# State loads, result rows and the spread of dense units in a fused decoder layer

**Profile.** The page is one execution under the profiler, slowest core; times in us unless marked ns, Lnnn a source line. Parts: engine busy times, 40 slices in busy tenths (PEclk is TensorE's granted clock), DMA queues, the critical chain, the costliest instruction groups (busy, mean ns, idle before and its releaser), DMA issues.

```text
span 1721.4 us, 31229 instructions; the slowest of 8 cores (1700.4 to 1721.4 us)
## 1 busy us (share of the span) xinstructions
PE 1435.0 (83%) x9525; PEld 804.2 (47%) x9525; DVE 779.4 (45%) x1383; ACT 598.8 (35%) x1104; POOL 594.3 (35%) x1041
## 2 busy tenths in 40 slices
PE   3877735698999878898999877997899978799996
PEld 2546534344555443344555433554455533355442
DVE  3254445432566634413566354313565615443315
ACT  2542321245444313245444231336344403222204
POOL 2415422184654211474544101651344301333200
PEclk9998957899999989898999998998899989899998
DMA  8330046631543475523544657312344347644362
GB/s 171 65 74 2 8 107 181 130 67 30 94 94 74 98 143 136 111 50 59 96 74 75 150 107 166 68 28 47 56 75 75 75 86 155 143 80 94 68 107 72
DMA packets 39722, 154.51 MB, mean 90 GB/s; under 512 B 4147, under 2 KB 16152, under 8 KB 26719
## 3 DMA queue, kind: packets, MB, share of 16 engines
q0 software_dynamic: 18288, 112.81, 37.2%
q1 hardware_dynamic: 21279, 39.72, 7.2%
HBM read 250.54 MB, written 15.49 MB: 155 GB/s over the span
## 4 chain that ended last, share of the span: by engine, by line
PE 65%; DVE 8%; issue 8%; DMA 8%; ACT 6%; POOL 3%; SPq 1%; DVEq 1%; ACTq 0%; POOLq 0%
PE pb L956 17%; PE pb L989 8%; PE pb L652 7%; PE pb L732 6%; PE pb L970 6%; PE pb L1015 2%; PE pb L664 2%; DMA xt<-x_p 2%; PE pb L637 2%; PE pb L641 2%; PE pb L827 2%; PE pb L846 1%; DMA xt<-x_s 1%; PE pb L832 1%; PE pb L619 1%
## 5 line engine op out<-in xcount | busy, mean ns | idle before, releaser
L956 PE MATMUL pb<-hTf,wr 128*128 128x512 bf16 x1408 | 343.7, 390 | 4.0 <-DVE rowf L1580 2.3
L956 PEld LDWEIGHTS pb<-hTf,wr 128*128 128x128 bf16 x1408 | 135.2, 100 | 145.6 <-issue 20.5
L989 PE MATMUL pb<-wr,uniA 128*128 128x512 bf16 x704 | 165.1, 394 | 18.2 <-DVE xt L1598 9.9
L1819 POOL TENSOR_TENSOR dgf<-ident_b,fwT 128x384 bf16<-128x384 bf16 x176 | 142.0, 830 | 0.0
L732 PE MATMUL pb<-cbp,dgc 128*128 128x512 bf16 (+2 forms) x620 | 126.2, 340 | 15.0 <-POOL dgc L1741 14.0
L1628 POOL TENSOR_TENSOR small<-small,mhalf 128x1 f32<-128x1 f32 x51 | 28.3, 555 | 297.2 <-DVE small L1312 202.1
L1741 POOL TENSOR_TENSOR dgc<-ident_b,cwT 128x1024 bf16<-128x1024 bf16 x64 | 118.2, 1854 | 34.5 <-PE pb L734 20.0
L652 PE MATMUL pb<-hTa,wr 128*128 128x512 bf16 x512 | 125.3, 389 | 0.0
L989 PEld LDWEIGHTS pb<-wr,uniA 128*128 128x128 bf16 x704 | 70.1, 101 | 104.1 <-issue 31.2
L1246 ACT ACTIVATE sig<-pb,colsT 128x512 f32<-128x512 f32 x110 | 68.3, 622 | 92.1 <-PE pb L970 73.7
L1195 ACT ACTIVATE PTm<-pb 128x512 bf16<-128x512 f32 x102 | 60.8, 596 | 99.2 <-PE pb L827 99.1
(11 more groups left out here) (357 smaller groups left out, 2631.3 us busy)
## 6 DMA issues: line engine op xcount, KB each, us to landing
wr<-w_up POOLq DMA_DIRECT2D x44, 1024.0 KB, 8.4
wr<-w_in POOLq DMA_DIRECT2D x24, 1024.0 KB, 9.4
wr<-w_down POOLq DMA_DIRECT2D x16, 1024.0 KB, 8.4
xt<-x_p SPq DMA_DIRECT2D x17, 512.0 KB, 8.0
wr<-w_out POOLq DMA_DIRECT2D x8, 1024.0 KB, 8.5
wr<-w_pg POOLq DMA_DIRECT2D x8, 1024.0 KB, 8.2
y_p<-xt SPq DMA_DIRECT2D x15, 512.0 KB, 3.0
uniC<-x_p SPq DMA_DIRECT2D x13, 512.0 KB, 6.2
```

The costliest lines, as they stand in the source:

```text
L956: ins = pe.matmul(o[:, 0:c1 - c0], lhsT=wbuf(("wu", b, i))[:, kc, q * 128:(q + 1) * 128], rhs=htf(c0, c1)[:, kc, :], start=kc == 0, stop=k ...
L989: ins = pe.matmul(bank("down", b, h, t), lhsT=act_rows(t * 128, t * 128 + 128)[:, k0 + kk, :], rhs=wbuf(("wd", b, h, g))[:, kk, :], start= ...
L1819: ins = pool.tensor_tensor(out=dgf[ui][:, q, :, :], in0=ident_b[:].unsqueeze(1).to_broadcast([128, 3, 128]), in1=fw3[:, :, chunks[q]].unsq ...
```

**Timings so far.**

| what | value |
| --- | --- |
| median of 3 runs | 1726.06 us (1722.79 to 1726.48) |
| profiled execution | 1722.61 us, span of its slowest core 1721.4 us |
| spans of the 8 cores | 1700.4 to 1721.4 us |
| TensorE matmul busy | 1435.0 us (83%) |
| DVE, ACT, POOL busy | 779.4, 598.8, 594.3 us |
| DMA packets | 154.51 MB |

**Reference program.**

```python
def _layer(x, p, conf_buf, dn_buf, S, ffn_buf, ...):
    u = _rmsnorm(x, norm_mix_g) @ w_in
    c_val, c_gate, qkv, z, b_in, a_in = _split_cols(u)
    conf_out, conf_buf_new = _conformer_conv(c_val, c_gate, conf_buf, ...)   # GLU, causal conv of 31, LayerNorm, swish
    qkv_c, dn_buf_new = _causal_dwconv(qkv, dn_buf, dn_conv_w)               # causal conv of 4
    ...
    o, S_new = _gated_delta_chunked(q, k, v, g, beta, S)                     # chunked delta rule, state S per head
    o = _rmsnorm(o, dn_norm_g) * silu(z)
    x = x + concat([conf_out, o]) @ w_out
    up, ffn_buf_new = _causal_dwconv(_rmsnorm(x, norm_ffn_g) @ w_up, ffn_buf, ffn_conv_w, ffn_conv_b)
    gate, val = split(up, 2)
    x = x + (silu(gate) * val) @ w_down
    x = x + (p @ w_ple) * sigmoid(x @ w_ple_gate)
    return x, conf_buf_new, dn_buf_new, S_new, ffn_buf_new
y = _rmsnorm(x, norm_final_g)          # D_MODEL 1024, D_FF 2816, 4 heads of 128x128 state
# outputs: y of prompt and samples, and the new conv histories and states of both
```

**Modification.** The loads of the first two heads' states become a unit of their own (`s0in`) right behind the last `uh` unit; before, they were issued at `eg`, the step ahead of the states. The history rows of convolution inputs that the samples return (`hists`) move from steps behind the delta rule to places among the first block's convolution units. In the count by which dense units are spread, a state step now counts as three steps. The last `otail` of the later blocks comes behind four dense units that follow the last step. The final norm writes its result into `xa`, two row buffers in `uniC`, in turn, and the loads of the next block's rows wait for the norm (`y`) where they waited for the store (`y_out`); new waits guard `xa`.

```diff
@@ -110,7 +110,10 @@
 
 def beside_first(b):
 
-    out = [("z", b, c) for c in range(4)] + [("confhist", b)] + [("glu", b, k) for k in range(4)] + [("uh", b, c) for c in range(11)] + [("cconv", b, k, g) for k in range(4) for g in range(4)] + [("ln", b, piece, 0) for piece in range(5)]
+    out = [("z", b, c) for c in range(4)] + [("confhist", b)] + [("glu", b, k) for k in range(4)] + [("uh", b, c) for c in range(11)] + [("s0in", b)]
+    for k in range(4):
+        out += [("cconv", b, k, g) for g in range(4)] + [("hists", b, 0, 0) if k == 0 else ("hists", b, 1, k - 1)]
+    out += [("ln", b, piece, 0) for piece in range(5)]
     return [(mix_cols(u), [u]) for u in out] + [(40, us) for us in norm_units(b + 1)]
 
 
@@ -219,20 +222,27 @@
         if b == LASTP:
             steps += [[("histp", b, kind, g)] for kind in range(2) for g in range((1, 3)[kind])]
         if b == 0:
-            steps += [[("hists", b, kind, g)] for kind in range(2) for g in range((1, 3)[kind])]
             dense = beside_first(b)
         else:
             dense = ffn_units(b - 1, norm_units(b + 1) if b < LASTB else [])
+        if b:
+            steps.remove([("otail", b, nt - 1)])
         total = sum(cols for cols, us in dense)
-        put, done = 0, 0
+        put, done, passed = 0, 0, 0
+        whole = sum(3 if us[0][0] in ("statesv", "stateso") else 1 for us in steps)
         for n, us in enumerate(steps):
             for u in us:
                 yield u
-            while put < len(dense) and (done < total * (n + 1) / (len(steps) * (1.38 if b else 1.0)) or n == len(steps) - 1):
+            behind = 0
+            passed += 3 if us[0][0] in ("statesv", "stateso") else 1
+            while put < len(dense) and (done < total * passed / (whole * (1.38 if b else 1.0)) or n == len(steps) - 1):
                 for u in dense[put][1]:
                     yield u
                 done += dense[put][0]
                 put += 1
+                behind += n == len(steps) - 1
+                if b and behind == 4:
+                    yield ("otail", b, nt - 1)
         if b == 0:
             for t in range(1, nt):
                 yield ("xin", 0, t)
@@ -510,6 +520,10 @@
 
     def xrow(t):
         return xt[:, t, :] if t < 4 else x5
+
+    def yrow(t):
+
+        return xa[t % 2]
 
     def ptile(t):
         return ptile4[:, t, :] if t < 4 else ptx
@@ -1127,6 +1141,9 @@
             elif kind == "cconv":
                 k, g = u[2], u[3]
                 if g == 3:
+                    if k == 0 and b >= 2:
+                        for t in range(sum(BLOCKS[b - 2])):
+                            act.wait_ge(*done("y_out%d" % t, b - 2))
                     for r, (c0, c1) in enumerate(rngs(b)):
                         n = min(c1, L) - c0
                         if ns:
@@ -1613,7 +1630,15 @@
                 dve.wait_ge(*done("frst", b, t))
                 dve.wait_ge(*done("gfin", 0))
                 dve.wait_ge(*done("xple", b, t, 1))
-                dve.scalar_tensor_tensor(out=xrow(t), in0=xrow(t), scalar=sm[:, 3:4], in1=gfin_bc[:], op0=ALU.mult, op1=ALU.mult).then_inc(*sig("y", b, t))
+                if t >= 2:
+                    dve.wait_ge(*done("y_out%d" % (t - 2), b))
+                else:
+                    for tt in range(sum(BLOCKS[b + 2]) if b + 2 <= LASTB else 0):
+                        dve.wait_ge(*done("hb", b + 2, tt, "mix"))
+                    for q in range(4 if b < LASTB else 0):
+                        dve.wait_ge(*done("usave", b, 10, q))
+                    dve.wait_ge(*filled("fconv", b, 10, 3, last_range(b)))
+                dve.scalar_tensor_tensor(out=yrow(t), in0=xrow(t), scalar=sm[:, 3:4], in1=gfin_bc[:], op0=ALU.mult, op1=ALU.mult).then_inc(*sig("y", b, t))
             elif kind in ("histp", "hists"):
                 what, g = u[2], u[3]
                 ncol = (32, 4, 4)[what] if kind == "histp" else (128, 48, 32)[what]
@@ -1885,12 +1910,12 @@
                     sp.wait_ge(*filled("oi", 0, npt))
                     sp.wait_ge(*filled("s", 0, npt, 3, 3))
                 elif t < sum(BLOCKS[b - 1]):
-                    sp.wait_ge(*done("y_out%d" % t, b - 1))
+                    sp.wait_ge(*done("y", b - 1, t))
                 else:
                     sp.wait_ge(*filled("qkv", b, 15, last_range(b)))
                 rows = (first_tile(b) + t) * 128
                 sp.dma_start(out=xrow(t), in_=x_s if t >= npt else x_p[rows:rows + 128, :]).then_inc(*landed("x_in%d" % t, b))
-            elif kind == "eg":
+            elif kind == "s0in":
                 sp.wait_ge(*filled("uh", 10))
                 for h in range(2):
                     sp.dma_start(out=S0f[h], in_=st_S[:, h, :, :].rearrange("s k v -> k s v")).then_inc(*landed("S0f_in%d" % h, h))
@@ -1909,7 +1934,7 @@
                 t = u[2]
                 dst = y_s if t >= npt else y_p[(first_tile(b) + t) * 128:(first_tile(b) + t + 1) * 128, :]
                 sp.wait_ge(*done("y", b, t))
-                sp.dma_start(out=dst, in_=xrow(t)).then_inc(*landed("y_out%d" % t, b))
+                sp.dma_start(out=dst, in_=yrow(t)).then_inc(*landed("y_out%d" % t, b))
             elif kind == "histp":
                 what, g = u[2], u[3]
                 sp.wait_ge(*drained(kind, what, g))
```

**Effect.** Change in run time: -0.95%.

The changed kernel takes 1707.24 us (median) against 1724.88 us of the kernel before in the same comparison: ratio 0.9905, 95% interval 0.9885 to 0.9926, that is 16.4 us less (12.8 to 19.8). The ratio is taken from the executions in the faster of the chip's two states and is not the quotient of the medians. The forecast was 1681 us, 45 us less.

A forecast was written before the change was run, and what follows sets the result against it. TensorE was taken to bound most of the kernel, but not where the change acts. First block, boundaries and transpose came to 55 us together, counted as 45 because waits overlap: 1681 us, between 1657 and 1707.

The forecast's parts named there:

- The boundaries: Block boundaries: x loads no longer wait for the result's store; 9 us at each of two, 3 at the third, about 21.
- The first block: First block: early state loads, x loads freed from history stores, and more dense work between state steps; about 26 us.
- The first state load: First block, sample states: TensorE waits for this load; loading the states early takes its 9.79 us away.
- The idle time that dense units should fill between the states: First block, between state steps: more dense work, mostly LayerNorm pieces, may fill 5 us more.
- The x loads no longer behind the history stores: End of first block: history rows stored among the convolutions free the x loads; 11 us of up to 13.8 idle.
- The transpose: Last output transpose of a block: behind four dense units two waits lose some 8 us; the first block keeps its own.
- The way to be slower: Bare chunk chain in first block, result rows holding DVE at boundaries: 50 us against 45, ending at 1731 us; slower 0.03.

**Why the forecast was right in direction and counted too much.**

The direction was right and the size wrong: 45 us were counted, 16.4 came. What carried the direction is the smallest term of the sum, 8 us, and a part of the first block's 26. The main cause of the measured gain is the last output transpose of the later blocks, put behind dense units: with it alone put back the kernel took 0.9990 (0.9971 to 1.0009) of the time before, so that nearly all of the gain was gone, and the two stages that it stands in had become 12.1 us shorter. The second is the first block's order: with it alone put back the kernel took 0.9968 (0.9953 to 0.9983). These two losses, 14.6 and 10.9 us, are more together than the whole gain, so the parts do not simply add. The new result rows gave nothing: with them alone put back the ratio was 0.9905, as with them.

**The boundaries, forecast at 21 us: none of it came. This is the step that failed.** At a boundary one block's result leaves the rows of x and the next block's rows are loaded into them. The forecast read a store of 12.92 us ahead of the load, took the store away and counted 9, 9 and 3 us for it. It missed why the store took that long when the median store took 3.0 us: two weight groups of 1 MB load at the same moment. Freed of its wait, the x load starts earlier, but into the same crowd: it took 18.20 us on the chain where it had taken 8.23 behind the store, and the transfer engines were busy 95% of the 18 us in which it was under way. In 24 us from the last result row the DMA share was 0.83 before and 0.81 after. With these two groups cut to an eighth the x load took 9.37 us and the kernel 14.7 us less. "DMA: Bandwidth & Descriptors" of the Trainium skill says (Rules for kernel authors) that transfers issued from different engines run on the same 16 DMA engines and interleave. This case's runs agree: the rows, issued by SyncE, landed in 9.37 us instead of 18.20 when the weights, issued by GpSimd, were fewer. The weights are not the whole of it: with them cut and the rows loaded behind the store again, the last load took 3.7 us instead of 8.7 and landed no later (20.4 against 20.9 us from the end of `ple`, medians of the cores). By the stages the first two boundaries took 97.9 us before and 96.5 after, and the third, to the end of its output projection, 24.3 and 24.8. The guards of the two result rows, the new waits ahead of them, also delayed the last result row at the first boundary by some 1.7 us (13.86 against 12.14 us).

**The first block, forecast at 26 us: 7.8 us in the trace, 10.9 us by the run with its order put back.** Three terms were in it, and two of them gave nothing that is left in the time.

- The first state load, 9.79 us: it went from the chain, and the first state product came 8.6 us earlier on the slowest core (233.3 against 241.9 us; 6.0 by the median of the cores). But the first block's output projection ended at 314.3 us as at 314.0 before. Between the states now stand LayerNorm and the next block's norms, and ACT works through its units in program order: it sat 15.32 us idle for a row load that SyncE issued only behind a state store and the reload that follows it. The state phase took 52.3 us, first to last product, against 36.2.

```profile
261.12 1.06 ACT L1082 ACTIVATE sqt<-uniC 128x1024 bf16<-128x1024 f32 x1 [15.32 <-DMA uniC<-x_p]
```

- The idle time that dense units should fill between the states, 5 us: they bring chain, not TensorE work. Busy time in the state phase of the kernel before:

```profile
242.00:278.00 36.00, 17.05 (x181) 16.62 (x180) 20.30 (x58) 4.32 (x5) 14.18 (x13) 0.64 0.56 159
```

and of the changed one:

```profile
233.00:286.00 53.00, 18.15 (x185) 17.66 (x186) 28.58 (x65) 12.44 (x18) 21.66 (x17) 0.63 0.47 139
```

TensorE's 17.05 us became 18.15 in a stretch 17 us longer; DVE and ACT each had 8 us more to do. With a state step counted once the phase shrank to 39.4 us, began 9.2 us later, and the first output projection ended only 2.4 us sooner.

- The x loads no longer behind the history stores, 11 us: right in mechanism, with 7.8 us measured. From the end of the output projection to the end of the next GLU products it took 16.4 us where it took 24.2, and with the first block's order put back it took 23.3. This is all that the trace shows of the first block's 26 us.

**The transpose, forecast at 8 us: right in mechanism, too small.** The waits were 5.6 and 4.9 us, the first block kept its own (10.1 us) as foretold, and the two `down` stages became 6.3 and 5.8 us shorter. With the transpose alone put back the kernel lost 14.6 us, and the same two stages were 6.6 and 7.0 us longer. The two waits came to 10.5 us, of which 0.3 was left, against 8 counted; the stages gained somewhat more than the waits.

**The way to be slower** forecast the result rows to hold DVE for stores of 12 us at each boundary. That did not come: DVE idled at most 1.91 us before any result row. Nor did the thinner dense units make the first block longer up to its output projection (314.3 us against 314.0).

**What to carry to other kernels.**

A long transfer on the chain is a question before it is a term: where a store of usually 3 us takes 12, look for what else is in flight, since a transfer that is freed of one wait joins the same crowd, as the x load here did (18.20 us after 8.23). Count what moved units bring by engine: a dense unit that is mostly norms and loads fills no gap of TensorE, and on engines that work in order it can stand ahead of the chain it was to accompany. A wait of TensorE for a short tail, with independent products ready behind it, is the cheap gain: taking two waits of 10.5 us together away shortened their stages by 12.1 us.

**What was not expected of the hardware.**

- The load of 512 KB of x rows took 4.1 to 19.8 us from issue to landing in one execution of the changed kernel (median 8.0), and a store of the same size 2.6 to 12.2 us (median 2.9).
- Spreading the first block's units otherwise (a state step counted once) changed which PSUM bank the second block's output projection starts on, some 370 us later. TensorE waited 5.84 us there for the bank, and the like wait at the next boundary shrank from 5.6 us to 1.3.
- On the cores of one execution, all with the same program, the last x load at the second boundary of the changed kernel took 12.8 to 19.2 us.
